# Twelve weight tiles of the tail loaded during the attention, into finished head pairs' values

## The chip, the cores and the metric

One Trainium2 chip, all 8 cores. The kernel computes one encoder block over 1024 tokens; each core makes the output of its own 128 tokens. The metric is device microseconds of the slowest core. Five engines run side by side on a core: PE (TensorE, matmul), PEld (its weight loads), DVE (VectorE), ACT (ScalarE), POOL (GpSimd), with SP (SyncE) issuing most DMAs. Each takes its instructions in the order of the program and waits on semaphores.

## What is computed

The reference, cut to what matters here (`l` is the one layer, `q_full`, `k_full`, `v` come from low-rank projections):

```python
attn = block_attention(q_full, k_full, v).reshape(b, s, MLA_N_HEADS * MLA_V)   # 16 heads
y_mla = attn @ w_mla_out[l]
g_ssm, g_mla = jnp.split(gates, N_BRANCHES, axis=-1)
mixed = (g_ssm * y_ssm + g_mla * y_mla) @ w_out[l]
x = x + rms_norm(mixed, norm_mix_post[l])

hm = rms_norm(x, norm_mlp_pre[l])
ff = jnp.square(jax.nn.relu(hm @ w_up[l])) @ w_down[l]
x = x + rms_norm(ff, norm_mlp_post[l])
```

All is float32. D_MODEL is 1024 and D_FF is 4096.

## The kernel before

**The weight stream.** All weights come as one stream of 173 tiles of 128 x 1024 float32 (512 KB), in the order of use. Class `Weights` moves them. SP loads tile n into a ring of raw buffers (`load`, L163); ACT copies it, rounded, into a hi buffer (`split_hi`, L175, the copy at L185), DVE subtracts that from the raw tile into a lo buffer (`split_lo`, L187, L189), and PE multiplies three times, hi by hi, hi by lo and lo by hi (`three`, L197 to L201). Semaphore `lo_done` counts tiles whose lo part is made, which also frees the raw buffer; `used` counts tiles that PE has finished, which frees the hi and lo buffers. There are 5 raw buffers and 4 hi and lo buffers until the tail. The tail makes the rings longer (`deepen`), to 15 raw and 6 hi and lo buffers, from tile `T_DEEP` = `T_OUT` on.

**Numbers of the tiles.** Key tiles 91 and 92 (`T_K`), w_mla_out 93 to 100 (`T_MLA`), w_out 101 to 108 (`T_OUT`), the feed-forward block 109 to 172 (`T_FF` to `T_END`), eight groups of 8 tiles in the order up 0, up 1, down 0, up 2, down 1, up 3, down 2, down 3.

**Attention** (`stage_attention`). The values of all heads are made first, `values_hi` and `values_lo`, each [128, 8 token blocks, 1024], in 16 pieces of 512 columns (ACT L1308, DVE L1364). Then 8 head pairs are run in a software pipeline written out by hand. For pair j PE makes the scores of head 2j (`scores`), transposes the probabilities of the head before (`turn_p`), makes keys of the next pair (`keys`), the scores of head 2j+1, and the product of probabilities and values of pair j-1 (`probs_v`, which signals `pv_mm`). DVE takes the maximum of a head's scores (`maximum`), ACT the exponential, DVE the reciprocal of the sum, POOL multiplies by it (L1247). Keys and transposed probabilities are split into hi and lo like the weights. Three w_mla_out tiles are split among the pairs (`EARLY`), three more at the end, and PE runs four of the eight tiles (`attended`, `MLA_EARLY` = 4) around the last heads' work. SP loads tiles 77 to 100 in this stage, each as `lo_done` frees a raw buffer, and then has nothing to do. The stage ends with a barrier of all engines (L1132 in the waits).

**Tail** (`stage_tail`). SP issues tiles 101 to 110, which need no wait, then the two norm rows and x, then tile 111 and so on, each when a raw buffer is free. PE does w_mla_out tiles 97 to 100 by column halves, so that DVE can mix the first half (`mix`, gates and the other branch) while PE does the second; the mixed rows are transposed (`turn(MIX)`, L1867) and multiplied by w_out, whole tiles 101 to 104 and then 105 to 108 by halves. Then comes the norm between the two blocks. ACT squares the product (L1721), a root follows, DVE weighs the product with the post row (`weigh`, L1798), again with the row of the next norm (`weigh_again`, L1803), and forms `mixed` = weighted product x root + x row (L1831), which PE transposes (`turn(HM)`) for the feed-forward block. POOL has made x times the row (L1709). Behind that DVE adds the residual to x (L1836), whose own norm is needed only at the first relu. In ACT's and DVE's queues this block of work stands behind the splits of tile 111 (`after_tile(T_FF - 1)`: the order is written out, with tiles split 4 ahead of PE), and the split of tile 112 stands behind it. The 64 feed-forward tiles follow, with four groups of transposes between them, and a last norm.

## Time and profile before

| | us |
|---|---|
| median of 3 runs | 802.64 (800.62 to 804.68) |
| profiled execution, time | 806.82 |
| profiled execution, span of the slowest core (core 0) | 804.9 |
| spans of the others | 790.6 to 801.0 |
| PE busy | 740.5 (92%) |
| DVE busy | 609.5 (76%) |
| ACT busy | 424.1 (53%) |
| DMA queue q1 | 100.61 MB, 40% of 16 engines' span |

The engine figures are shares of the span of core 0. A busy PE is not PE at its peak, since its matmuls are pipelined. The share of busy time is a mean over stages with different limits, so what a change in one stage is worth must be read in that stage. In the page's slices each digit is a tenth of the slice. In a timeline row the number in square brackets is the time for which the engine had been idle, and the name behind the arrow is what ended it.

### The profile page before, as it was taken

How to read it: one execution, taken by the hardware profiler on the slowest of the kernel's cores; microseconds unless marked ns; L12 is line 12 of the kernel's file. 1: busy time of each engine (PE TensorE's matmuls, PEld its weight loads, DVE VectorE, ACT ScalarE, POOL GpSimd, SP SyncE). 2: the span in 40 equal slices, each digit the busy share in tenths (PEclk: the TensorE clock that was granted, in tenths of full speed). 3: DMA queues.
4: the chain of work that ended last, by engine and by line, in shares of the span. 5: the costliest groups of instructions: out<-in, count | busy, mean ns of one | idle time of the engine just before them, and what ended most of it. 6: DMA issues, size and time to landing. Idle time of an engine off the chain costs nothing. (4 is left out here: it accounts for less than half of the span.)

```text
span 804.9 us, 10283 instructions; the slowest of 8 cores (790.6 to 804.9 us)
## 1 busy us (share of the span) xinstructions
PE 740.5 (92%) x3824; PEld 615.9 (77%) x3824; DVE 609.5 (76%) x781; ACT 424.1 (53%) x616; POOL 194.1 (24%) x271
## 2 busy tenths in 40 slices
PE   3999999999999999999999997997899997499996
PEld 3997788888888888888888766885677775278885
DVE  4643998788797777967878586787687776589996
ACT  5634255644434334344443555765576654378874
POOL 1000122507152171522716581200212210100000
PEclk9999999999999999999999998999999999799999
DMA  8725113121303212052131367449010008999993
GB/s 249 227 51 151 53 53 104 53 106 53 98 28 105 72 53 99 28 157 73 53 99 35 103 189 237 135 133 297 4 53 26 2 0 251 318 339 319 341 318 125
DMA packets 29585, 104.40 MB, mean 130 GB/s; under 512 B 3936, under 2 KB 4320, under 8 KB 29408
## 3 DMA queue, kind: packets, MB, share of 16 engines
q1 hardware_dynamic: 28512, 100.61, 40.0%
q0 software_dynamic: 1024, 3.15, 1.5%
q8 instruction: 30, 0.49, 0.3%
q14 instruction: 19, 0.16, 0.1%
HBM read 102.17 MB, written 1.57 MB: 129 GB/s over the span
## 5 line engine op out<-in xcount | busy, mean ns | idle before, releaser
L189 DVE TENSOR_TENSOR w_lo<-w_raw,w_hi 128x1024 fp32r<-128x1024 f32 x117 | 150.1, 1311 | 66.3 <-ACT w_hi L185 65.7
L199 PE MATMUL proj<-hT_hi,w_hi 128*128 128x512 f32 x384 | 154.9, 403 | 3.8 <-DVE w_lo L189 2.6
L185 ACT ACTIVATE w_hi<-w_raw 128x1024 fp32r<-128x1024 f32 x117 | 120.1, 1056 | 61.4 <-PE proj L201 33.3
L200 PE MATMUL proj<-hT_lo,w_hi 128*128 128x512 f32 x384 | 151.7, 395 | 0.0
L201 PE MATMUL proj<-hT_hi,w_lo 128*128 128x512 f32 x384 | 150.9, 393 | 0.0
L739 DVE SCALAR_TENSOR_TENSOR conv_sum<-conv_in,vec,conv_sum 128x1024 f32<-128x1024 f32 x96 | 129.4, 1348 | 3.4
L199 PEld LDWEIGHTS proj<-hT_hi,w_hi 128*128 128x128 f32 x384 | 72.2, 188 | 20.6 <-DVE w_lo L189 3.0
L201 PEld LDWEIGHTS proj<-hT_hi,w_lo 128*128 128x128 f32 x384 | 72.2, 188 | 16.6
L200 PEld LDWEIGHTS proj<-hT_lo,w_hi 128*128 128x128 f32 x384 | 72.3, 188 | 15.4
L524 POOL TENSOR_TENSOR conv_in<-conv_in,vec 128x14 f32<-128x14 f32 x48 | 12.3, 257 | 240.4 <-ACT conv_in L631 240.4
L682 ACT ACTIVATE conv_sum<-conv_sum 128x1024 f32<-128x1024 f32 x24 | 25.5, 1061 | 81.9 <-DVE conv_sum L739 81.9
L544 POOL TENSOR_TENSOR x_weighted<-x_tok,state_weights_selected 128x256 f32<-128x256 f32 x42 | 50.2, 1226 | 3.1 <-DVE state_weights_selected L895 3.1
L1247 POOL TENSOR_SCALAR probs<-probs,soft_rden 128x1024 f32<-128x1024 f32 x16 | 18.0, 1124 | 119.8 <-DVE soft_rden L1383 119.8
L631 ACT ACTIVATE conv_in<-proj 128x512 f32<-128x512 f32 x48 | 25.9, 591 | 37.8 <-PE proj L201 36.7
L734 DVE TENSOR_SCALAR conv_sum<-conv_in,vec 128x1024 f32<-128x1024 f32 x24 | 22.0, 915 | 28.9 <-POOL conv_in L526 28.8
L189 DVE TENSOR_TENSOR w_lo<-w_raw_more,w_hi 128x1024 fp32r<-128x1024 f32 x32 | 37.8, 1221 | 1.2 <-ACT w_hi L185 0.9
L834 DVE SCALAR_TENSOR_TENSOR states<-ps_state,vec,states 128x256 f32<-128x256 f32 x72 | 31.4, 478 | 8.4 <-PE ps_state L1060 7.8
L185 ACT ACTIVATE w_hi<-w_raw_more 128x1024 fp32r<-128x1024 f32 x32 | 32.5, 1055 | 3.5 <-DMA w_raw_more<-in_stream 2.9
L541 POOL TENSOR_TENSOR x_weighted<-x_tok,state_weights 128x256 f32<-128x256 f32 x28 | 27.6, 1017 | 8.0 <-PE ps_state L1057 8.0
L1364 DVE TENSOR_TENSOR kT_lo<-ps_k,kT_hi 64x512 fp32r<-64x512 f32 x30 | 20.6, 688 | 8.9 <-ACT kT_hi L1259 8.2
L980 PEld LDWEIGHTS turned<-ident,conv_sum 128*128 128x128 f32 x192 | 22.3, 141 | 3.8 <-issue 0.7
L980 PE MATMUL turned<-ident,conv_sum 128*128 128x128 f32 x192 | 24.9, 272 | 0.3 <-ACT x_tok L622 0.3
(378 smaller groups left out, 1762.1 us busy)
## 6 DMA issues: line engine op xcount, KB each, us to landing
w_raw<-in_stream SPq DMA_DIRECT2D x123, 512.0 KB, 5.1
w_raw_more<-in_stream SPq DMA_DIRECT2D x50, 512.0 KB, 16.3
n_x<-in_x SPq DMA_DIRECT2D x8, 512.0 KB, 9.0
group_rows<-in_rows POOLq DMA_DIRECT2D x8, 256.0 KB, 4.3
scratch_y<-y_off POOLq DMA_DIRECT2D x8, 128.0 KB, 3.3
probs<-scratch_y SPq DMA_DIRECT2D x1, 1024.0 KB, 8.1
n_row<-in_rows SPq DMA_DIRECT2D x1, 512.0 KB, 7.5
gate_ssm<-in_rows SPq DMA_DIRECT2D x1, 512.0 KB, 7.0
```

Of the source, the lines that this page charges most:

```text
L185: self.nc.scalar.activation(self.hi_of(n)[:], self.raw_of(n)[:], ACT.Copy).then_inc(self.hi_done, 1)
L189: self.nc.vector.tensor_tensor(self.lo_of(n)[:], self.raw_of(n)[:], self.hi_of(n)[:].bitcast(F32), ALU.subtract).then_inc(self.lo_done, 1)
L199: pe.matmul(out, a[0], b[0], start=start, stop=False)
L200: pe.matmul(out, a[0], b[1], start=False, stop=False)
L201: return pe.matmul(out, a[1], b[0], start=False, stop=stop)
L541: last = nc.gpsimd.tensor_tensor(heads(xs[pair_of(n) % len(xs)][:, d, :]), heads(x_tok[:, p, :]), per_head(w_tab[:, d, p, group_heads(g)]) ...
L544: last = nc.gpsimd.tensor_tensor(heads(xs_at(n)), heads(x_tok[:, p, :]), per_head(w_sel[:, p, group_heads(g)]), ALU.mult)
L631: nc.scalar.activation(pad[:, h * TT // 2:(h + 1) * TT // 2, EDGE:EDGE + P], proj[(2 * u + h) % 3][:].rearrange("p (t c) -> p t c", t=TT / ...
L682: nc.scalar.activation(acc[u % 2][:], acc[u % 2][:], ACT.Silu).then_inc(feat_done, 1)
L739: last = nc.vector.scalar_tensor_tensor(out=to, in0=source(k), scalar=vec[:, ch + k:ch + k + 1], in1=to, op0=ALU.mult, op1=ALU.add)
L834: last = nc.vector.scalar_tensor_tensor(out=states[:, d, :], in0=product_at(p), scalar=scalar, in1=states[:, d, :], op0=ALU.mult, op1=ALU.add)
L980: last = pe.transpose(turned[:, p * P:(p + 1) * P], acc[u % 2][:, p, :], ident[:])
```

## The change

Twelve raw tiles of the tail (104 to 115) get their buffers in space that, during the attention, holds the values. The values get a layout in which a head pair's hi and lo parts are adjacent, as large as two weight tiles. When PE has finished `probs_v` of pair j (`pv_mm` at j+1), for j from 0 to 5, SP loads two tiles into that pair's space (`load_ahead`). The space of the last two pairs becomes the tail's four additional hi and lo buffers. `T_DEEP` moves to tile 104, so tiles 101 to 103 go through the 5 old raw buffers and are loaded at the end of the attention; the raw ring of the tail has 17 buffers instead of 15. The hi and lo rings change at tile 101 as before (`T_HALVES`).

PE runs a fifth w_mla_out tile in the attention, behind the last `probs_v`; the tail begins with three by halves. In the first pair DVE's maximum of head 1 moves behind a key split, and PE transposes the probabilities of head 0 before making the second half of the next keys. In the tail x and the two rows are loaded first. POOL has a second operation, the product of the two norm rows; DVE weighs the w_out product directly with that for the next norm and weighs the second half for the residual only after the split for the feed-forward block. The last row's buffer is shared with the post row's, and the scratch tile of the squares with `mixed`.

```diff
--- before.py
+++ after.py
@@ -91,14 +91,17 @@
 T_MLA = T_K + 2
 T_OUT = T_MLA + KT
 T_FF = T_OUT + KT
-T_DEEP = T_OUT
+T_HALVES = T_OUT
+T_DEEP = T_OUT + 3
+TILE_BYTES = 4 * KT * P
+SHARED_AT = 229344 - 16 * TILE_BYTES
 FF_ORDER = ("up", 0), ("up", 1), ("down", 0), ("up", 2), ("down", 1), ("up", 3), ("down", 2), ("down", 3)
 T_END = T_FF + KT * len(FF_ORDER)
 SLOT_FIRST = (0, 2, 5)
 SLOT_COUNT = (2, 3, 1)
 RAW = 5
 HL = 4
-RAW_MORE, HL_MORE = 10, 2
+RAW_MORE, HL_MORE = 12, 2
 RAW_DEEP, HL_DEEP = RAW_MORE + RAW, HL_MORE + HL
 AHEAD = 4
 
@@ -150,16 +153,17 @@
         return self.raw[n % RAW] if n < T_DEEP else self.raw_deep[(n - T_DEEP) % RAW_DEEP]
 
...
     def load(self, queue, n):
         if n < T_DEEP:
@@ -172,15 +176,19 @@
                 queue.wait_ge(self.lo_done, n - RAW_DEEP + 1)
             queue.dma_start(self.raw_deep[m % RAW_DEEP][:], self.stream[n]).then_inc(self.deep_loaded[m % RAW_DEEP], 16)
 
+    def load_ahead(self, queue, n, slot):
+
+        queue.dma_start(slot, self.stream[n]).then_inc(self.deep_loaded[n - T_DEEP], 16)
+
     def split_hi(self, act, n):
         if n < T_DEEP:
             act.wait_ge(self.loaded[n % RAW], 16 * (n // RAW + 1))
         else:
             m = n - T_DEEP
             act.wait_ge(self.deep_loaded[m % RAW_DEEP], 16 * (m // RAW_DEEP + 1))
-        if HL <= n < T_DEEP:
+        if HL <= n < T_HALVES:
             act.wait_ge(self.used, n - HL + 1)
-        elif n >= T_DEEP + HL_MORE:
+        elif n >= T_HALVES + HL_MORE:
             act.wait_ge(self.used, n - HL_DEEP + 1)
         self.nc.scalar.activation(self.hi_of(n)[:], self.raw_of(n)[:], ACT.Copy).then_inc(self.hi_done, 1)
 
@@ -1141,7 +1149,7 @@
         w, kvtok, qlat, ident, sine, cosine, attT = (keep[n] for n in ("w", "kvtok", "qlat", "ident", "sine", "cosine", "attT"))
         partial, y_stat = keep["partial"], keep["y_stat"]
         latT, qlatT = parts("latT", [P, 2, SEQ]), parts("qlatT", [P, 2, P])
-        v = parts("values", [P, TT, A_HEADS * VD])
+        v = keep["values"]
         kT = [parts(f"kT{s}", [P, SEQ]) for s in range(2)]
         qT = [parts(f"qT{s}", [P, 2 * P]) for s in range(2)]
         probs = sb("probs", [P, 2, SEQ])
@@ -1204,7 +1212,10 @@
 
         def v_at(i, part):
             half, p = divmod(i, TT)
-            return v[part][:, p, half * HALF:(half + 1) * HALF]
+            return v[:, half * PAIRS // 2:(half + 1) * PAIRS // 2, part, p * P:(p + 1) * P]
+
+        def by_pair(bank):
+            return bank.rearrange("p (j c) -> p j c", j=PAIRS // 2)
 
         def wait_v(engine, i):
 
@@ -1224,7 +1235,16 @@
         def _(sp):
             sp.wait_ge(keep["y_out"], 16 * GROUPS)
             sp.dma_start(y, ap["y"]).then_inc(y_in, 16)
-            for n in range(T_V + RAW - 1, T_OUT):
+            for n in range(T_V + RAW - 1, T_MLA + RAW):
+                w.load(sp, n)
+            for j in range(PAIRS):
+                if j in EARLY:
+                    w.load(sp, T_MLA + RAW + EARLY[j])
+                if j < RAW_MORE // 2:
+                    sp.wait_ge(pv_mm, j + 1)
+                    for slot in (2 * j, 2 * j + 1):
+                        w.load_ahead(sp, T_DEEP + slot, keep["raw_ahead"][slot][:])
+            for n in range(T_MLA + KT, T_DEEP):
                 w.load(sp, n)
 
         @block.gpsimd
@@ -1305,7 +1325,7 @@
             nc.scalar.activation(y_root[:], y_stat[:], ACT.Sqrt).then_inc(y_rooted, 1)
...
-                nc.scalar.activation(v_at(i, 0), V_BANKS[i % 4], ACT.Copy).then_inc(v_hi, 1)
+                nc.scalar.activation(v_at(i, 0), by_pair(V_BANKS[i % 4]), ACT.Copy).then_inc(v_hi, 1)
...
@@ -1410,7 +1430,7 @@
             nc.vector.reciprocal(y_root[:], y_root[:]).then_inc(y_rstd, 1)
             for i in range(2 * TT):
                 dve.wait_ge(v_hi, i + 1)
-                minus(v_at(i, 1), V_BANKS[i % 4], v_at(i, 0)).then_inc(v_lo, 1)
+                minus(v_at(i, 1), by_pair(V_BANKS[i % 4]), v_at(i, 0)).then_inc(v_lo, 1)
...
@@ -1449,8 +1469,10 @@
                 inverse(2 * j)
                 if more:
                     split_k(j + 1, 0, 0)
+                if j == 0:
+                    split_k(j + 1, 0, 1)
                 maximum(2 * j + 1)
-                if more:
+                if more and j:
                     split_k(j + 1, 0, 1)
                 inverse(2 * j + 1)
                 if j in EARLY:
@@ -1530,7 +1552,7 @@
                 for t in range(t0, t1):
                     if t % (TT // 2) == 0:
                         pe.wait_ge(pt_lo, 4 * j + 3 + t // (TT // 2))
-                    last = three(pe, ps_o[:, 0:2 * P], [u[:, t, j * P:(j + 1) * P] for u in v], [u[:, t, :] for u in pT],
+                    last = three(pe, ps_o[:, 0:2 * P], [v[:, j, n, t * P:(t + 1) * P] for n in range(2)], [u[:, t, :] for u in pT],
                                  t == 0, t == TT - 1)
                 if t1 == TT:
                     last.then_inc(pv_mm, 1)
@@ -1619,17 +1641,20 @@
                 scores(2 * j + 1)
                 if j:
                     probs_v(j - 1, 0, PV_FIRST)
+                if j == 0:
+                    turn_p(0)
                 if more:
                     keys(j + 1, 1)
                 if j:
                     probs_v(j - 1, PV_FIRST, TT)
-                turn_p(2 * j)
+                    turn_p(2 * j)
             for n in range(2):
                 attended(n)
             turn_p(A_HEADS - 1)
             for n in range(2, MLA_EARLY):
                 attended(n)
             probs_v(PAIRS - 1, 0, TT)
+            attended(MLA_EARLY)
 
 
 def stage_tail(nc, ap, keep, sem):
@@ -1644,13 +1669,14 @@
         def parts(name, shape):
             return [sb(f"{name}_{n}", shape, F32R) for n in ("hi", "lo")]
         w, ident, attT, partial = (keep[n] for n in ("w", "ident", "attT", "partial"))
-        w.deepen([sb(f"w_raw_more{s}", [P, D_MODEL]) for s in range(RAW_MORE)],
-                 *([sb(f"w_{n}_more{s}", [P, D_MODEL], F32R) for s in range(HL_MORE)] for n in ("hi", "lo")))
+        w.deepen(keep["raw_ahead"], *keep["parts_ahead"])
         gate_mla, gate_done = keep["gate_mla"], keep["gate_done"]
-        x, post_row, pre_row, last_row = (sb(f"tail_{n}", [P, D_MODEL]) for n in ("x", "post_row", "pre_row", "last_row"))
+        x, post_row, pre_row = (sb(f"tail_{n}", [P, D_MODEL]) for n in ("x", "post_row", "pre_row"))
+        last_row = post_row
         mixT, hmT, ffT = parts("mixT", [P, KT, P]), parts("hmT", [P, KT, P]), parts("ffT", [P, D_FF // P, P])
         ff = [sb(f"ff{s}", [P, D_MODEL]) for s in range(2)]
-        mixed, weighted, junk = sb("mixed", [P, D_MODEL]), sb("weighted", [P, D_MODEL]), sb("tail_junk", [P, D_MODEL])
+        mixed, weighted = sb("mixed", [P, D_MODEL]), sb("weighted", [P, D_MODEL])
+        junk = mixed
         stat, root = sb("tail_stat", [P, 3, 2]), sb("tail_root", [P, 3])
         mixed_x, mixed_w = ff[1], ff[0]
         acc = [keep["wide"]] + [ps(f"tail_acc{n}", [P, D_MODEL]) for n in (1, 2)]
@@ -1686,16 +1712,15 @@
 
         @block.sync
         def _(sp):
-            for n in range(T_OUT, T_OUT + RAW_MORE):
-                w.load(sp, n)
             def load_row(row, at, done):
                 sp.dma_start(row[:], ap["rows"][at:at + D_MODEL].partition_broadcast(P)).then_inc(done, 16)
 
+            sp.dma_start(x[:], ap["x"][0:P, :]).then_inc(x_in, 16)
+            load_row(pre_row, R_MLP_PRE, row_in)
             load_row(post_row, R_POST, row_in)
-            load_row(pre_row, R_MLP_PRE, row_in)
-            sp.dma_start(x[:], ap["x"][0:P, :]).then_inc(x_in, 16)
-            for n in range(T_OUT + RAW_MORE, T_END):
+            for n in range(T_DEEP + RAW_MORE, T_END):
                 w.load(sp, n)
+            sp.wait_ge(weighted_done, 2)
             load_row(last_row, R_MLP_POST, last_in)
             for h in range(2):
                 sp.wait_ge(out_done, h + 1)
@@ -1707,6 +1732,8 @@
             pool.wait_ge(row_in, 32)
             pool.wait_ge(x_in, 16)
             nc.gpsimd.tensor_tensor(mixed_x[:], x[:], pre_row[:], ALU.mult).then_inc(mixed_x_done, 1)
+            pool.wait_ge(mixed_x_done, 1)
+            nc.gpsimd.tensor_tensor(pre_row[:], pre_row[:], post_row[:], ALU.mult).then_inc(mixed_x_done, 1)
 
         @block.scalar
         def _(act):
@@ -1792,15 +1819,10 @@
                 chained(nc.vector.tensor_tensor(mixed[:, cs], acc[0][:, cs], gate_mla[:, cs], ALU.mult))
                 nc.vector.tensor_tensor(mixed[:, cs], mixed[:, cs], partial[:, cs], ALU.add).then_inc(mixed_done, 1)
 
-            def weigh(n, h, row):
+            def weigh(n, h, row, to=weighted, done=weighted_done):
                 cs = half_columns(h)
                 dve.wait_ge(squared, 2 * n + h + 1)
-                nc.vector.tensor_tensor(weighted[:, cs], acc[2][:, cs], row[:, cs], ALU.mult).then_inc(weighted_done, 1)
-
-            def weigh_again(h):
-                cs = half_columns(h)
-                dve.wait_ge(weighted_done, h + 1)
-                nc.vector.tensor_tensor(mixed_w[:, cs], weighted[:, cs], pre_row[:, cs], ALU.mult).then_inc(mixed_w_done, 1)
+                nc.vector.tensor_tensor(to[:, cs], acc[2][:, cs], row[:, cs], ALU.mult).then_inc(done, 1)
 
             for n in range(T_MLA + HL + 2, T_END):
                 w.split_lo(dve, n)
@@ -1817,20 +1839,20 @@
                 if n == after_tile(T_FF - 1):
                     dve.wait_ge(row_in, 32)
                     dve.wait_ge(x_in, 16)
+                    dve.wait_ge(mixed_x_done, 2)
+                    weigh(0, 0, pre_row, mixed_w, mixed_w_done)
                     weigh(0, 0, post_row)
-                    weigh_again(0)
                     mean(0)
-                    weigh(0, 1, post_row)
+                    weigh(0, 1, pre_row, mixed_w, mixed_w_done)
                     inverse(0)
-                    dve.wait_ge(mixed_x_done, 1)
                     for h in range(2):
-                        if h:
-                            weigh_again(h)
                         cs = half_columns(h)
                         dve.wait_ge(mixed_w_done, h + 1)
                         nc.vector.scalar_tensor_tensor(out=mixed[:, cs], in0=mixed_w[:, cs], scalar=root[:, 0:1], in1=mixed_x[:, cs],
                                                        op0=ALU.mult, op1=ALU.add).then_inc(hm_done, 1)
                     split(HM)
+                    weigh(0, 1, post_row)
+                    dve.wait_ge(weighted_done, 2)
                     for h in range(2):
                         cs = half_columns(h)
                         nc.vector.scalar_tensor_tensor(out=x[:, cs], in0=weighted[:, cs], scalar=root[:, 0:1], in1=x[:, cs],
@@ -1888,22 +1910,22 @@
                         c = FF_TURN.index(n)
                         turn(FF0 + c, ff[c % 2], ff_done, (c + 1, c + 1))
 
-            def by_column_halves(to, left, at, first, start, split=None):
+            def by_column_halves(to, left, at, first, start, split=None, begin=HK):
 
                 for h in range(2):
-                    for i in range(HK, KT):
+                    for i in range(begin, KT):
                         pe.wait_ge(w.lo_done, first + i + 1)
                         if split is not None and h == 0 and i == HK:
                             pe.wait_ge(t_lo, 2 * split + 2)
                         last = half_tile(to, left, at, first, i, h, start, True)
                         if h:
                             last.then_inc(w.used, 1)
-                        if first == T_MLA and h and i == HK + 1:
+                        if first == T_MLA and h and i == KT - 2:
                             turn(MIX, mixed, mixed_done, (1, 2), (0,))
                     if h == 0:
                         last.then_inc(half_done, 1)
 
-            by_column_halves(acc[0], attT, 0, T_MLA, False)
+            by_column_halves(acc[0], attT, 0, T_MLA, False, begin=MLA_EARLY + 1)
             product(acc[2], mixT, 0, T_OUT, True, False, MIX, HK)
             by_column_halves(acc[2], mixT, 0, T_OUT, False, MIX)
             turn(HM, mixed, hm_done, (1, 2))
@@ -1945,6 +1967,14 @@
                 keep["hT"] = [sb(f"hT_{n}", [P, KT, HC], F32R, hidden) for n in ("hi", "lo")]
...
+            ctx.enter_context(nc.sbuf_tensor("values_and_tiles", [P, 2 * PAIRS * D_MODEL], F32, side="right"))
+
+            def shared(name, slot, shape, dt):
+                return nc.alloc_sbuf_tensor_at(name, shape, dt, offset=SHARED_AT + slot * TILE_BYTES)
+            keep["values"] = shared("values", 0, [P, PAIRS, 2, D_MODEL], F32R)
+            keep["raw_ahead"] = [shared(f"w_raw_ahead{n}", n, [P, D_MODEL], F32) for n in range(RAW_MORE)]
+            keep["parts_ahead"] = [[shared(f"w_{part}_ahead{n}", RAW_MORE + HL_MORE * i + n, [P, D_MODEL], F32R) for n in range(HL_MORE)]
+                                   for i, part in enumerate(("hi", "lo"))]
             keep["attT"] = [ctx.enter_context(nc.sbuf_tensor(f"attT_{n}", [P, KT, P], F32R, side="right")) for n in ("hi", "lo")]
             keep["wide"] = ctx.enter_context(nc.psum_tensor("wide_bank", [P, SEQ], F32))
             keep["partial"] = ctx.enter_context(nc.sbuf_tensor("merge_partial", [P, D_MODEL], F32, side="right"))
```

## Rows read from the trace of the kernel before

**Rows 1.** page, part 2: DMA busy share, 40 slices of 20.1 us

```profile
DMA  8725113121303212052131367449010008999993
```

**Rows 2.** windows, core 0: us, busy us (instructions) by engine, clock, DMA share, GB/s

```profile
690.00:700.00 10.00, 0.87 (x4) 0.38 (x2) 2.21 (x4) 3.70 (x7) 2.34 (x1) 0.71 1.02 327
```

**Rows 3.** timeline, PE, core 0, tail: start us, us, what, [idle before <-releaser]

```profile
664.23 0.47 PE L199 MATMUL wide_bank<-w_hi,attT_hi 128*128 128x512 f32 x1 [1.56 <-PEq L1132]
674.15 1.12 PE L1867 MATMUL tail_turned<-ident,mixed 128*128 128x128 f32 x4 [4.04 <-DVE mixed L1793]
676.34 0.63 PE L199 MATMUL wide_bank<-w_hi,attT_hi 128*128 128x512 f32 x1
677.40 0.39 PE L199 MATMUL tail_acc<-w_hi_more,mixT_hi 128*128 128x512 f32 x1
690.26 0.39 PE L200 MATMUL tail_acc<-w_lo_more,mixT_hi 128*128 128x512 f32 x1
690.48 0.39 PE L201 MATMUL tail_acc<-w_hi_more,mixT_lo 128*128 128x512 f32 x1
702.09 1.11 PE L1867 MATMUL tail_turned<-ident,mixed 128*128 128x128 f32 x4 [11.22 <-DVE mixed L1831]
711.14 0.50 PE L199 MATMUL wide_bank<-w_hi,hmT_hi 128*128 128x512 f32 x1 [0.61 <-DVE w_lo L189]
```

**Rows 4.** timeline, ACT, core 0, the tail

```profile
670.33 1.06 ACT L185 ACTIVATE w_hi_more<-w_raw_more 128x1024 fp32r<-128x1024 f32 x1 [4.07 <-DMA w_raw_more<-in_stream]
695.81 1.06 ACT L185 ACTIVATE w_hi<-w_raw 128x1024 fp32r<-128x1024 f32 x1 [6.96 <-DMA w_raw<-in_stream]
696.89 1.28 ACT L1735 ACT_TABLE_LOAD   x1
```

**Rows 5.** chain that ended last, last weight tile: start us, us, what

```profile
793.24 1.07 ACT w_hi L185
```

**Rows 6.** timeline, DVE, core 0, around the stage boundary

```profile
658.72 2.36 DVE L189 TENSOR_TENSOR w_lo<-w_raw,w_hi 128x1024 fp32r<-128x1024 f32 x2
665.35 2.36 DVE L189 TENSOR_TENSOR w_lo<-w_raw,w_hi 128x1024 fp32r<-128x1024 f32 x2 [1.45 <-ACT w_hi L185]
672.68 0.69 DVE L1792 TENSOR_TENSOR mixed<-wide_bank,gate_mla 128x512 f32<-128x512 f32 x1
```

**Rows 7.** page, part 6: issues, KB each, median us to landing

```profile
w_raw<-in_stream SPq DMA_DIRECT2D x123, 512.0 KB, 5.1
```

**Rows 8.** timeline, core 5, ACT then PE, the norm before the feed-forward block

```profile
681.92 1.06 ACT L185 ACTIVATE w_hi<-w_raw 128x1024 fp32r<-128x1024 f32 x1 [3.72 <-DMA w_raw<-in_stream]
688.20 1.12 PE L1867 MATMUL tail_turned<-ident,mixed 128*128 128x128 f32 x4 [6.14 <-DVE mixed L1831]
```

**Rows 9.** timeline, PE, core 0, the first head pair

```profile
569.98 0.50 PE L199 MATMUL ps_k<-latT_hi,w_hi 128*128 128x512 f32 x1 [3.20 <-DVE kT_lo L1364]
```

**Rows 10.** timeline, ACT, core 0: a contiguous and a four-piece write of 512 columns

```profile
525.56 0.60 ACT L1308 ACTIVATE values_hi<-ps_s 128x512 fp32r<-128x512 f32 x1 [1.16 <-PE ps_s L201]
573.54 0.60 ACT L1279 ACTIVATE pT_hi<-ps_pt 128x512 fp32r<-128x512 f32 x1 [0.26 <-PE ps_pt L1521]
```

**Rows 11.** timeline, core 0, POOL and DVE at one time, then L1709 alone

```profile
582.48 1.13 POOL L1247 TENSOR_SCALAR probs<-probs,soft_rden 128x1024 f32<-128x1024 f32 x1 [2.62 <-DVE soft_rden L1383]
583.17 1.51 DVE L189 TENSOR_TENSOR w_lo<-w_raw,w_hi 128x1024 fp32r<-128x1024 f32 x1 [0.78 <-ACT w_hi L185]
693.89 2.34 POOL L1709 TENSOR_TENSOR ff<-tail_x,tail_pre_row 128x1024 f32<-128x1024 f32 x1 [39.79 <-DMA tail_x<-in_x]
```

**Rows 12.** timeline, core 5, POOL L1709 begun while DVE made a w_lo

```profile
680.15 2.68 POOL L1709 TENSOR_TENSOR ff<-tail_x,tail_pre_row 128x1024 f32<-128x1024 f32 x1 [33.72 <-DMA tail_x<-in_x]
```

**Rows 13.** span and clock of the cores

```profile
core 0: 804.9 us, clock 0.982
core 1: 800.4 us, clock 0.984
```

**Rows 14.** timeline, SP, core 1, start of the tail

```profile
662.51 5.67 SPq L173 DMA_DIRECT2D w_raw_more<-in_stream  x10
```

11 lines of the change are left out of this document (6 added, 5 removed).

## The prediction, made before the changed kernel was run

> **What bounds the kernel now.** I read the slices of the page, then windows over the last 250 us, then the timelines of PE, ACT, DVE and SP across the boundary between attention and tail; the spans of the cores come in where the sum is set against the median. The reader is to see three things. First, the slices: the DMA engines rest from 563 us to 664 us, while the attention runs, and then stand at 9 tenths or more until 785 us [rows 1]. Second, the windows: at 690 to 700 us PE is busy 0.87 of 10 us while the DMA share is 1.02 [rows 2]: the tail starts short of weights. Third, the idle times of PE in the tail [rows 3]: 1.56 us at the boundary, 4.04 us before the first transpose, 11.22 us before the transposes of the norm. ACT takes the weight tiles in order, and its rows say why: the first tail tile (101) came after 4.07 us of waiting, and tile 111, which its queue has ahead of the norm's squares, after 6.96 us [rows 4]. From 711.14 us PE runs the 61 tiles from 112 on. A tile is six matmuls of 512 columns that start 0.227 us apart (two neighbours: 690.26 and 690.48, [rows 3]), 1.36 us in all. Delivery is slower: tile 111 is taken as it lands at 695.81 us [rows 4], the last (172) at 793.24 us [rows 5], 61 tiles in 97.4 us, 1.60 us each.
>
> **The sum, on core 0, step by step.** After the change tiles 104 to 115 are in before the tail. Tiles 101 to 103 are issued as the parts of 96, 97 and 98 are made. DVE ends those of 97 and 98 at 659.9 and 661.1 us [rows 6], so the last of the three has over 10 us until its use; the median from issue to landing is 5.1 us [rows 7].
>
> (a) Boundary. The fifth output tile costs PE 1.36 us and stands after the last head pair, where PE idles 1.56 us while ACT and DVE finish that pair [rows 3]. It is hidden; without that cover it would cost 1.36 us. The tail starts at 664.2 us as before.
>
> (b) To the merge. DVE makes the parts of 99 and 100 until 667.7 us [rows 6]. Tile 101 needs no wait, so it follows at once (1.2 us), then the first mix (two operations of 0.7 us, the first in [rows 6]): 670.4 us, where the first transpose stood at 674.15 us [rows 3]. From transpose to first w_out tile took 3.25 us, in which six matmuls of the last w_mla_out tile ran at the lower clock behind the 4 us pause (0.63 us for one that takes 0.39 us, [rows 3]), 1.2 us more than at full clock; without the pause I take 2.1 us, four transposes and then ACT's and DVE's copies. The w_out product starts at 672.5 us instead of 677.40 us: 4.9 us gained.
>
> (c) The w_out product took 13.5 us (677.40 to 690.87 us), paced by DVE's parts rather than by arrivals, and keeps it: end at 685.9 us.
>
> (d) The norm. Tile 111's hi part takes the place of tile 105's, freed 2.0 us before the product's end, and takes 1.06 us. The square-root table follows (1.28 us) and the first transpose came 5.2 us after that load began (696.89 to 702.09 us, [rows 3, 4]). This makes 685.9 - 0.8 + 5.1 = 690.2 us, a pause of 4.3 us in place of 11.22 us. Core 5 is a natural trial: its tile 111 came earlier and its pause was 6.14 us [rows 8]. There the split ran until 0.9 us after the product's end, here until 0.8 us before it: 6.14 - 1.7 = 4.4 us. Weighing with one product row made by POOL saves a DVE operation of 0.7 us, but on the second half only. Gain so far 11.9 us.
>
> (e) Resumption. Tile 112 ran 9.05 us after that transpose (711.14 - 702.09). The weighing of the second half for x now stands ahead of the residual, 0.7 us, of which 0.3 us is won back by the earlier second transpose: 9.45 us, so 699.6 us. Gain 11.5 us.
>
> (f) The stream. 61 tiles of 1.36 us and four groups of transposes of 0.9 us are 86.8 us; it took 88.2 us (711.14 to 799.35 us), the rest lying in waits for the last tiles. Gain 12.9 us. Is supply enough? The buffers hold 17 tiles. During the norm they fill up to tile 128 (three rows and 13 tiles from 664.2 us, 16 x 1.6 = 26 us). After 699.6 us DMA needs 44 x 1.6 = 70 us for the rest, while the last is needed 60 x 1.42 = 85 us later, less 3 us for ACT and DVE. Less 5 us for a landing this leaves 7 us.
>
> (g) First head pair. PE waits 3.20 us for the second half of the keys [rows 9], behind a maximum on DVE. Moving the maximum behind the split frees the keys, but the probabilities' transposes now come first on PE, and the second exponential, behind the maximum, starts 1.5 us later on ACT, ahead of the next key split. I get from -1.5 to +0.5 us and take -0.3 us.
>
> (h) Values in a new layout. The 16 copies on ACT and 16 on DVE write four pieces of 128 columns. ACT writes such pieces for pT in 0.60 us, as long as a contiguous copy [rows 10]. Cost nothing, either way. SP passes its waits for finished pairs long before it must issue 101.
>
> (i) POOL. It has two operations of 2.34 us in the tail, one of them new. Before, L1709 ran at 693.89 us [rows 11], while DVE idled. Now x and two rows are the tail's first loads, so POOL starts near 671 us, just where DVE's parts pace PE. DVE's w_lo that began 0.69 us into a POOL operation took 1.51 us instead of 1.22 us [rows 11]; the other way round POOL took 2.68 instead of 2.34 us [rows 12]. Bounds: nothing, if they fall between DVE's waits, and 2 x 2.34 = 4.7 us, if each holds up a part in full. DVE has some half of its work there in operations that read two SBUF tensors; I take 2.0 us, inside both ends. That this is a hold rather than a slowdown is what the Trainium skill says (page "SBUF — State Buffer", section "SBUF: two separate sides"): the pair of ports is an exclusive lock and the loser blocks for the whole instruction. The trace agrees in both directions. By the page the sum goes to the upper end, by the one row it would be about 1 us.
>
> Sum for the profiled execution: 804.9 - 12.9 - 0.3 + 2.0 = 793.7 us of span; with the 1.9 us between its span and its time (806.8) 795.6 us. But that execution was 4.2 us above the median of 802.64 us, and core 0 was its straggler: core 1 had 800.4 us [rows 13]. The new tail no longer hangs on arrivals, so each core needs the same time from its start: 793.7 + 0.3 - 664.2 = 129.8 us. Core 1, which started the tail at 662.5 us [rows 14], then ends at 792.0 us, or 793.9 us as a time. Its 802.3 us before is near the median. **I forecast 794.0 us.**
>
> **The rivals.** (1) Supply binds again. For it: PE wants a tile every 1.42 us with the transposes, delivery gives one in 1.60 us, and the margin is 7 us at the end. Against it: the 17 tiles in hand. If delivery took 1.85 us per tile it would come 11 us later and the stream would end 4 us later: 798 us. (2) POOL's two operations miss DVE altogether, and the first pair gives its 1.5 us: 791 us; with the gain that core 0 alone shows, 789 us. (3) POOL and DVE exclude each other in full: each of POOL's two operations stops a part on DVE from its start to its end, and each stop goes through to PE: 794.0 + 4.7 - 2.0 = 796.7 us. For it speaks that both rows show the later engine held; against it, that DVE's operations of 1.2 us can as well hold POOL. This is the outcome by the rule of the Trainium skill named above. (4) The front of the tail gains little: the norm's pause stays at core 5's 6.1 us and the merge waits as before, because tiles 101 to 103 still come late. Then about 5 us of the 12.9 us are left, with POOL's hold 3 us: 799.5 us. Against it speak the landing times. (5) Slower than before, by one mechanism: the clock. After its pauses PE ran at the lower level: 690 to 700 us has 0.71 of full clock [rows 2], and behind the pause of 4 us too a matmul took 0.63 us in place of 0.39 us [rows 3]. All short pauses stay, and if after one of them the clock stayed at 1.2 GHz into the stream, each us there would cost half a us. The gain of 8.6 us is gone after 17 us of that, and at 26 us the kernel is at 807 us. Against it: behind every pause of this trace the clock was back within 6 us.
>
> **How the numbers follow.** Forecast 0.60 (792 to 796 us); rival 1, 0.07; rival 2, 0.14; rival 3, 0.08; rival 4, 0.08; rival 5, 0.03. The range runs from rival 2's lower value to just short of rival 4: 788.5 to 798.8 us. A measurement of this kernel can tell about 0.5%, 4 us, from no change, so faster means below 798.6 us: forecast and rivals 1 to 3, 0.89; within, rival 4, 0.08; slower 0.03.
>
> **What would show it.** PE's idle time before the norm's transposes falls from 11.2 us to 4 to 6 us, and that before the first transpose from 4.0 us to below 1 us. ACT shows no wait for DMA in the tail, DMA engines rest some us around the norm, and from tile 112 to the end PE takes 87 us. w_lo operations of over 2 us near 673 us show the hold. The slices show the DMA engines at work from 583 us to 645 us. The forecast is wrong if ACT still waits for tiles, if the tail starts later than 664 us, or if DVE falls behind in the stream.

## The result, and the profile after

| | before | after |
|---|---|---|
| median, us | 802.36 (800.62 to 809.14, 6 runs) | 798.67 (796.67 to 800.85, 6 runs) |
| ratio, 95% interval | | 0.9944 (0.9921 to 0.9966) |
| profiled execution, time and span of the slowest core, us | 806.82, 804.9 (core 0) | 796.67, 794.8 (core 5) |

The change is faster by 0.56%, little more than the 0.5% that can be told from no change: 3.7 us between the medians, 4.5 us by the ratio, where 8.6 us were forecast. The median lies 4.7 us above the forecast and inside the range, which ended at 798.8 us, by 0.1 us. Busy times hardly moved; the slices of the page show that the transfers did. They answer to [rows 1]:

```profile
PE 741.8 (93%) x3824; PEld 617.3 (78%) x3824; DVE 611.5 (77%) x781; ACT 423.0 (53%) x616; POOL 196.7 (25%) x272
DMA  8705113121221212223122156629223317759990
```

From 556 to 656 us (slices 29 to 33, of 19.9 us each) the DMA engines now stand at 1 to 3 tenths instead of 0 or 1, and from 656 to 715 us at 5 to 7 tenths instead of 8 or 9. The timeline of SP, core 5 (start us, us of issuing, what), shows the first and the last of the twelve loads (neighbouring rows are merged, so x4 is two pairs) and the first loads of the tail:

```profile
583.79 0.80 SPq L181 DMA_DIRECT2D w_raw_ahead<-in_stream  x2
...
632.05 12.41 SPq L181 DMA_DIRECT2D w_raw_ahead<-in_stream  x4
656.15 4.82 SPq L172 DMA_DIRECT2D w_raw<-in_stream  x3
663.81 0.33 SPq L1718 DMA_DIRECT2D tail_x<-in_x  x1
```

The timeline of PE, core 5, answers to [rows 3]:

```profile
663.87 0.47 PE L207 MATMUL wide_bank<-w_hi,attT_hi 128*128 128x512 f32 x1 [0.32 <-PEq L1140]
666.27 0.50 PE L207 MATMUL wide_bank<-w_hi,attT_hi 128*128 128x512 f32 x1 [1.47 <-DVE w_lo L197]
...
668.22 0.63 PE L207 MATMUL wide_bank<-w_hi,attT_hi 128*128 128x512 f32 x1
...
673.29 0.46 PE L207 MATMUL tail_acc<-w_hi_ahead,mixT_hi 128*128 128x512 f32 x1 [0.80 <-DVE mixT_lo L1804]
...
678.35 0.50 PE L207 MATMUL tail_acc<-w_hi,mixT_hi 128*128 128x512 f32 x1 [1.26 <-DVE w_lo L197]
...
692.54 1.97 PE L1889 MATMUL tail_turned<-ident,mixed 128*128 128x128 f32 x8 [4.16 <-DVE mixed L1851]
...
701.44 0.50 PE L207 MATMUL wide_bank<-w_hi,hmT_hi 128*128 128x512 f32 x1 [0.16 <-DVE w_lo L197]
```

The 1.56 us at the boundary are 0.32 us, but PE now waits 1.47 us for the lo part of tile 99 right behind it. The 4.04 us before the merge's transposes are gone, and the 11.22 us before the norm's are 4.16 us. The new pause of 1.26 us inside the w_out product is POOL's. Its timeline and DVE's, core 5, at that place:

```profile
672.04 2.39 POOL L1734 TENSOR_TENSOR ff<-tail_x,tail_pre_row 128x1024 f32<-128x1024 f32 x1 [18.28 <-DMA tail_post_row<-in_rows]
674.50 2.71 POOL L1736 TENSOR_TENSOR tail_pre_row<-tail_pre_row,tail_post_row 128x1024 f32<-128x1024 f32 x1
```

```profile
673.06 0.68 DVE L1819 TENSOR_TENSOR mixed<-wide_bank,gate_mla 128x512 f32<-128x512 f32 x1
673.77 1.20 DVE L1820 TENSOR_TENSOR mixed<-mixed,merge_partial 128x512 f32<-128x512 f32 x1
674.89 3.40 DVE L197 TENSOR_TENSOR w_lo<-w_raw,w_hi 128x1024 fp32r<-128x1024 f32 x1
678.22 0.68 DVE L1804 TENSOR_TENSOR mixT_lo<-tail_turned,mixT_hi 128x512 fp32r<-128x512 f32 x1
```

The w_lo begins 0.39 us into POOL's second operation and ends 1.08 us after it (678.29 and 677.21 us): 3.40 us for an operation of 1.22 us. The operation at 673.77 us, both of whose inputs lie in SBUF, is held too (1.20 instead of 0.69 us); the one at 673.06 us, which reads PSUM (`wide_bank`), runs beside POOL at its usual 0.68 us.

**All cores.** The comparisons below use the lengths of the tail's stages, read from the PE timeline of every core of a profiled execution: tail start to first w_out tile; the w_out product; the norm's pause; first norm transpose to first transpose of the feed-forward block; from there to the end. Means over the cores, us:

| | to w_out | w_out | pause | to ff transposes | to the end | tail |
|---|---|---|---|---|---|---|
| before | 12.0 | 13.6 | 9.0 | 21.4 | 81.4 | 137.4 (134.1 to 140.6) |
| after | 8.7 | 16.1 | 4.2 | 21.5 | 80.9 | 131.3 (130.1 to 132.2) |
| before again (e1) | 12.1 | 13.6 | 8.4 | 21.5 | 80.2 | 135.9 (133.6 to 137.8) |
| after again (e2) | 8.7 | 16.2 | 4.2 | 21.5 | 80.9 | 131.4 |

In many executions one or more pairs of cores had a granted clock near 0.95 or lower and a longer span, so beside each ratio, which goes by the slowest core, stands the mean span of all cores with a clock above 0.975 in the timed runs, with a standard error that takes the cores as independent ("equal cores"). On the chip of e1 to e7 and e11 the kernel before stood at 794.8 ± 0.5 us by this measure.

### The profile page after: what moved, and what is told of

It is laid out like the page before. It is cut to its first block and busy times, and to the rows that moved or that the text cites. A ratio compares the mean times of both kernels' runs of the same rounds, so it can differ in the third digit from the quotient of the medians.

```text
span 794.8 us, 10286 instructions; the slowest of 8 cores (786.5 to 794.8 us)
## 1 busy us (share of the span) xinstructions
PE 741.8 (93%) x3824; PEld 617.3 (78%) x3824; DVE 611.5 (77%) x781; ACT 423.0 (53%) x616; POOL 196.7 (25%) x272
## 5 line engine op out<-in xcount | busy, mean ns | idle before, releaser
L197 DVE TENSOR_TENSOR w_lo<-w_raw_ahead,w_hi 128x1024 fp32r<-128x1024 f32 x33 | 38.9, 1218 | 1.6 <-ACT w_hi L193 1.5
L193 ACT ACTIVATE w_hi<-w_raw_ahead 128x1024 fp32r<-128x1024 f32 x33 | 33.1, 1053 | 3.8 <-PE tail_acc L209 3.4
```

Of the source, the lines that this page charges most:

```text
L193: self.nc.scalar.activation(self.hi_of(n)[:], self.raw_of(n)[:], ACT.Copy).then_inc(self.hi_done, 1)
L197: self.nc.vector.tensor_tensor(self.lo_of(n)[:], self.raw_of(n)[:], self.hi_of(n)[:].bitcast(F32), ALU.subtract).then_inc(self.lo_done, 1)
```

## The experiments

### Both kernels again

e1 is the kernel before and e2 the kernel after, unchanged.

> The kernel before, unchanged, for the spans of all its cores in several executions. Theory A (the slowest core's late start decides): the eight spans differ from execution to execution as in the profiled one, mean of the eight near 799 us, slowest 1 to 6 us above it; the tail of a core, from its start to the end, takes 134 to 141 us. Theory B (the profiled execution was a rare one): the mean of the eight spans is 795 to 797 us in most executions, so that the changed kernel's 792 us is only 3 to 5 us below it. Ratio 1.00 within its interval under both.

> The changed kernel, unchanged, for a second estimate beside the same runs of before. If the tail of each core is 6 us shorter (137.4 us before, 131.3 us after, means over the cores of the profiled executions) and nothing else differs, the ratio is 0.992. If the slowest core's start in the tail comes later than before, it is 0.995 to 0.998 and the starts in the profile lie later than the 656 to 664 us of before.

Measured: e1 1.0008 (0.9993 to 1.0023), 794.4 us on equal cores; e2 0.9957 (0.9922 to 0.9992), 791.3 ± 0.6 us. The comparison finds no difference where there is none, and the change gives 3.5 us on equal cores. Of e1's two theories the second holds: the cores of the profiled execution of before had a mean span of 799.1 us, on the slow side of what the kernel does. The tail is shorter by 4.5 us (135.9 to 131.4), one execution of each. On the cores above a clock of 0.975 alone, four of e1 and two of e2, it is 135.1 and 131.8 us, 3.3 us less. The ratio of e2 falls in the second branch of its expectation, but not for the reason given there: the tail starts at 656.9 to 670.2 us in e1 and at 656.5 to 670.2 us in e2.

### What the loads bring

e5 drops the loads during the attention and issues the twelve in the tail, behind x and the rows. e11 does the same for tiles 101 to 103 as well, ahead of x, so nothing of the tail is loaded early.

```diff
-                if j < RAW_MORE // 2:
-                    sp.wait_ge(pv_mm, j + 1)
-                    for slot in (2 * j, 2 * j + 1):
-                        w.load_ahead(sp, T_DEEP + slot, keep["raw_ahead"][slot][:])
...
             load_row(post_row, R_POST, row_in)
+            for slot in range(RAW_MORE):
+                w.load_ahead(sp, T_DEEP + slot, keep["raw_ahead"][slot][:])
```

> The changed kernel without its loads into the values' space during the attention: the twelve tiles are issued at the start of the tail, behind x and the two rows. All else stays, tiles 101 to 103 in the attention too. Theory A (the twelve tiles ahead are what the gain is made of): the norm's pause goes back to 7 us or more and ACT waits for tiles; 4 to 6 us longer than the changed kernel. Theory B (tiles 101 to 103 and the longer ring are enough): tile 111 comes some 25 us after the tail's start, just about when its buffers are free, and the stream is supplied to within 3 us; 0 to 3 us longer.

> The changed kernel with no tile of the tail loaded in the attention at all: 101 to 103 at the tail's start, then x and the rows, then the twelve. All edits of order stay. Theory A (of all early loads, the three ordinary tiles 101 to 103 are worth most): beside the kernel without load ahead alone (0.5 us longer than the changed one) a further 3 to 4 us longer, with a wait of 3 to 4 us before the first mix and of 3 to 5 us more in the norm. Theory B (the gain came from the order of the tail's work): 0 to 1 us longer than that kernel.

Measured: e5 0.9985 (0.9946 to 1.0025), 791.7 ± 0.6 us on equal cores; e11 1.0068 (1.0025 to 1.0112), 795.7 ± 0.7 us. The stages of e5 are 8.4, 16.9, 4.2 to 5.4 us, those of e11 11.5, 17.9, 4.6 us. ACT's timeline of e5, core 4, whose tail starts at 670.21 us, shows that it does wait for tiles:

```profile
681.64 1.06 ACT L193 ACTIVATE w_hi<-w_raw_ahead 128x1024 fp32r<-128x1024 f32 x1 [0.43 <-DMA w_raw_ahead<-in_stream]
684.47 1.06 ACT L193 ACTIVATE w_hi<-w_raw_ahead 128x1024 fp32r<-128x1024 f32 x1 [1.77 <-DMA w_raw_ahead<-in_stream]
```

That these waits cost so little is put down here to POOL, which stands in DVE's way in the same stretch, so that what is waited for both counts once; no run takes the loads away with POOL's work gone. In e11 the first wait is the old one of [rows 4]; its core 2 started the tail at 670.08 us:

```profile
676.07 1.06 ACT L193 ACTIVATE w_hi_ahead<-w_raw 128x1024 fp32r<-128x1024 f32 x1 [3.96 <-DMA w_raw<-in_stream]
```

So on equal cores three tiles (101 to 103) bring 4.0 us (795.7 to 791.7, each ± 0.6 or 0.7) and the twelve for which the change is named about 0.4 us, inside the errors. By the stages the twelve bring 0.7 us in the product and 0.3 us in the pause (on one core 1.2 us), by the ratios (0.9985 and 0.9957, with wide intervals) 2.3 us; so their worth is small, but known only to a us or two. With nothing early the kernel is no faster than before (slower by the ratio, 795.7 against 794.8 us on equal cores), so the longer ring, the fifth output tile and the new order bring no more than POOL's hold takes back. Nor is the shorter pause the loads' doing alone: from the tail's start to the norm's transposes e11 takes 34.0 us and e1 34.2 us, and what the pause has lost (8.4 to 4.6 us) the product has gained (13.6 to 17.9 us). For e11 3 to 5 us more had been expected in the norm.

### The small parts

e6 undoes the fifth output tile, e7 the new order of the first head pair on DVE and PE.

```diff
             probs_v(PAIRS - 1, 0, TT)
-            attended(MLA_EARLY)
...
-            by_column_halves(acc[0], attT, 0, T_MLA, False, begin=MLA_EARLY + 1)
+            by_column_halves(acc[0], attT, 0, T_MLA, False, begin=MLA_EARLY)
```

> The changed kernel with four output tiles in the attention, the fifth back in the tail. Theory A (the fifth is hidden behind the last pair's copies): 1 to 1.4 us longer in the tail, since PE has one more tile between start and merge. Theory B (the merge waits for DVE's parts of 99 and 100 and then mix, not for PE): no change, 0 to 0.5 us, since PE idles 1.6 us there anyway; the lower clock after that idle may go away, which would even be 0.5 to 1 us shorter.

> The changed kernel with the first head pair in its old order on DVE and PE. Prediction's step (g): 0.3 us longer (between 1.5 longer and 0.5 shorter). Theory B (the new order costs time where the clock is lower: from the merge of the SSM branch to the tail's start 110.5 us in the changed kernel beside 109.7 us before, on cores of like clock): 0.5 to 1 us shorter, and that stretch back at 109.7 us.

Measured: e6 0.9924 (0.9898 to 0.9950), 791.4 ± 0.6 us; e7 0.9971 (0.9919 to 1.0023), 791.0 ± 0.6 us: neither differs from the kernel after (791.3) beyond the errors, so a term of 0.3 us, as the forecast has for the first pair, can't be told here. In e6 the time to the first w_out tile is still 8.6 us: with four tiles PE is busier, and with five it waits 1.47 us, for DVE's part of tile 99 either way. The fifth tile is hidden, and it brings no gain.

### POOL's two products

e3 goes back to one product on POOL, with DVE weighing twice. e4 keeps both but makes POOL wait until tile 108 has its lo part, so that both fall behind the w_out splits.

```diff
             pool.wait_ge(x_in, 16)
+            pool.wait_ge(w.lo_done, T_FF)
```

> The changed kernel with POOL's product of the two norm rows undone (DVE weighs twice again, as before). Theory A (that product holds the w_lo of tile 103 for 2.2 us, and PE feels all of it): from the tail's start to the end of the w_out product 22.0 to 22.5 us in place of 24.5 us; the norm's pause as before 4.2 to 4.4 us; 1.5 to 2.3 us shorter in all. Theory B (the hold is absorbed by another wait): product end within 0.5 us of the changed kernel, time equal. Since x times its row still runs on POOL near 8 us after the start, a hold of up to 0.5 us stays under A.

> The changed kernel, with POOL's two operations held until DVE has made the lo part of tile 108. Theory A (POOL's operations hold DVE): no w_lo in the tail over 1.6 us near 673 us, the w_out product ends 2.2 to 2.7 us earlier from the tail's start (22 us in place of 24.5 us), and the whole is 2 to 2.5 us shorter. Theory B (the long w_lo costs nothing, since PE waits for something else): product end and time unchanged within 0.5 us. If the operations now delay the norm, its pause grows from 4.2 us to over 5 us.

Measured: e3 0.9936 (0.9898 to 0.9974), 789.5 ± 0.6 us on equal cores, w_out product 14.5 us instead of 16.2 us, so that it ends 23.1 us after the tail's start, where 22.0 to 22.5 us were expected. e4 0.9896 (0.9825 to 0.9966), 790.1 ± 0.8 us; its product takes 13.3 us, but the pause is 6.8 us and the tail 131.1 us, where 2 to 2.5 us less than 131.4 us were expected. The ratio, of three executions, looks better than that, but its interval is wide. DVE, then POOL, in the timeline of e4, core 0:

```profile
688.25 7.85 DVE L197 TENSOR_TENSOR w_lo<-w_raw_ahead,w_hi 128x1024 fp32r<-128x1024 f32 x3
```

```profile
688.51 3.22 POOL L1735 TENSOR_TENSOR ff<-tail_x,tail_pre_row 128x1024 f32<-128x1024 f32 x1 [30.21 <-DVE w_lo_ahead L197]
691.82 3.20 POOL L1737 TENSOR_TENSOR tail_pre_row<-tail_pre_row,tail_post_row 128x1024 f32<-128x1024 f32 x1
```

Three w_lo take 3.50 us undisturbed. Here they take 7.85 us, 4.35 us more, and each POOL operation 0.9 us more than 2.34 us: whichever comes second waits. The 2.8 us that the product lost (16.1 to 13.3) are POOL's, and e4 only moves them: the pause gains 2.6 us. Doing without the row product gives back 1.7 us of them, at a pause of 4.3 us: this part of the change costs more than it saves (789.5 against 791.3 us, each ± 0.6 us).

### The front of the tail, and POOL's work elsewhere

In the kernel after, the splits of tiles 99 and 100 stand behind the stage barrier, and PE waits for them (1.47 us). e9 moves them ahead of it on ACT and DVE. e10 also moves POOL's work out of the tail: x and the two rows are loaded into the first pairs' values, POOL multiplies after heads 7 and 11, and eight tiles instead of twelve are loaded ahead, into a ring of 16 with three buffers of the tail's own.

```diff
-            for n in range(T_MLA + len(EARLY) + 1, T_MLA + HL + 2):
+            for n in range(T_MLA + len(EARLY) + 1, T_OUT):
                 w.split_lo(dve, n)
             split_out(PAIRS - 1)
...
+                if h == 7:
+                    pool.wait_ge(keep["row_in"], 32)
+                    pool.wait_ge(keep["x_in"], 16)
+                    nc.gpsimd.tensor_tensor(mixed_x[:], x_row[:], pre_row[:], ALU.mult).then_inc(keep["mixed_x_done"], 1)
+                if h == 11:
+                    pool.wait_ge(keep["mixed_x_done"], 1)
+                    nc.gpsimd.tensor_tensor(pre_row[:], pre_row[:], post_row[:], ALU.mult).then_inc(keep["mixed_x_done"], 1)
```

> The changed kernel with the hi and lo parts of tiles 99 and 100 made in the attention, behind those of 98, while ACT and DVE wait for the last pair. Theory A (the start of the tail waits for these parts, and then for mix): from the tail's start to the w_out product 5.5 to 6.5 us in place of 8.3 to 9.4 us, and 2 to 3 us shorter in all, if POOL's operations, which do not move, now meet other parts. Theory B (w_out's parts pace the tail from its start): the gain at the merge is given back in the w_out product, 0 to 1 us in all. The last pair's own split may start up to 0.5 us later.

> The kernel with early splits, and in addition x and the two norm rows loaded in the attention into the first pairs' space and POOL's two products made there, between heads; eight weight tiles ahead in place of twelve, 16 raw buffers in place of 17. Theory A (POOL's operations cost the tail 2.5 us wherever DVE's parts pace PE): w_out product 13.3 to 13.5 us in place of 16.2 us, norm's pause 4.2 us, and 2 to 3 us shorter than the kernel with early splits alone; attention unchanged, since DVE's operations there mostly read PSUM. Theory B (the hold only moves): attention 1 to 2.5 us longer, time equal. Against theory of supply: four tiles fewer ahead cost nothing visible.

Measured, on another chip, where before stood at 803.23 us and at 796.0 ± 0.4 us on equal cores, and e12 below, which is after with its space moved by 96 bytes, at 792.4 ± 0.4 us: e9 0.9933 (0.9909 to 0.9957), 790.6 ± 0.4 us; e10 0.9887 (0.9848 to 0.9926), 786.2 ± 0.4 us. The stages, means of the cores: e9 6.0, 17.2, 4.2 us, tail 129.9 us; e10 6.0, 13.3, 4.2 us, tail 125.8 us, on every core within 0.3 us. e9 saves 2.7 us at the front, of which the product gives 1.1 us back: the parts come earlier and meet POOL in full. Against e10 its product is 3.9 us longer in the mean and 5.4 us on core 1 (18.6 us), which is more than the 4.7 us that POOL's two operations take alone; held in turn, they last 3.07 and 3.23 us there. So the front is as expected, and the tail gains 1.4 us instead of 2 to 3 us. Its timeline of DVE, core 3, has the three w_lo of e4 again:

```profile
675.24 7.25 DVE L197 TENSOR_TENSOR w_lo<-w_raw_ahead,w_hi 128x1024 fp32r<-128x1024 f32 x3 [0.26 <-ACT w_hi L193]
```

and e10, core 0, has them undisturbed, while POOL's product runs during the attention, beside DVE operations that read PSUM and keep their time (two take 1.29 us at 657.13 us, with POOL at rest, and at 609.69 us, where POOL works until 610.28 us):

```profile
609.69 1.29 DVE L1399 TENSOR_TENSOR pT_lo<-ps_pt,pT_hi 128x512 fp32r<-128x512 f32 x2
...
657.13 1.29 DVE L1399 TENSOR_TENSOR pT_lo<-ps_pt,pT_hi 128x512 fp32r<-128x512 f32 x2 [0.80 <-ACT pT_hi L1314]
658.56 4.63 DVE L198 TENSOR_TENSOR w_lo<-w_raw,w_hi 128x1024 fp32r<-128x1024 f32 x4
...
673.92 3.50 DVE L198 TENSOR_TENSOR w_lo<-w_raw_ahead,w_hi 128x1024 fp32r<-128x1024 f32 x3 [0.25 <-ACT w_hi L194]
```

```profile
607.90 2.38 POOL L1280 TENSOR_TENSOR mixed_x_ahead<-x_ahead,pre_row_ahead 128x1024 f32<-128x1024 f32 x1
```

PE's timeline, e10, core 0:

```profile
664.18 0.47 PE L208 MATMUL wide_bank<-w_hi,attT_hi 128*128 128x512 f32 x1 [0.32 <-PEq L1141]
...
670.23 0.47 PE L208 MATMUL tail_acc<-w_hi_ahead,mixT_hi 128*128 128x512 f32 x1 [0.81 <-DVE mixT_lo L1808]
...
687.64 1.97 PE L1893 MATMUL tail_turned<-ident,mixed 128*128 128x128 f32 x8 [4.15 <-DVE mixed L1855]
```

It starts the tail 0.3 us later than core 5 of after and stands at the norm's transposes 4.9 us sooner (687.64 and 692.54 us). This version beats both kernels, and by more than the 2 to 3 us over e9 that were expected (4.4 us on equal cores). Its attention pays little for it: from the merge of the other branch to the tail's start the cores take 105.9 us in the mean, 105.6 us in e9.

### The spacing of the matmuls

On six cores of e1 the last stage took 80.0 us, in after it takes 80.9 us. The starts of neighbouring matmuls on the hi and lo buffers `w_hi_more` and `w_lo_more` are 0.227 us apart (108 pairs from the norm on, e1, core 2), on `w_hi_ahead` and `w_lo_ahead` 0.233 us (108 pairs, core 5). PE's timeline of after, core 5:

```profile
721.27 0.39 PE L208 MATMUL tail_acc<-w_lo_ahead,ffT_hi 128*128 128x512 f32 x1
721.50 0.39 PE L209 MATMUL tail_acc<-w_hi_ahead,ffT_lo 128*128 128x512 f32 x1
721.73 0.39 PE L207 MATMUL tail_acc<-w_hi_ahead,ffT_hi 128*128 128x512 f32 x1
721.97 0.39 PE L208 MATMUL tail_acc<-w_lo_ahead,ffT_hi 128*128 128x512 f32 x1
```

The shared space begins 96 bytes past a multiple of 128. e12 moves it to the multiple; e13 is e10 with the same edit.

```diff
-SHARED_AT = 229344 - 16 * TILE_BYTES
+SHARED_AT = 229344 - 16 * TILE_BYTES - 96
```

> The changed kernel with the shared space 96 bytes lower, so that the tiles in it begin at a multiple of 128 bytes instead of at 96 bytes past one. Theory A (PE streams tiles slower from those places): in the feed-forward block matmuls on hi and lo parts in these buffers start 0.227 us apart as the others do (0.233 us in the changed kernel), and from the first feed-forward transpose to the end it takes 80.0 to 80.3 us in place of 80.9 us. Theory B (something else in the stream): 80.9 us as before it.

> The former kernel with the shared space aligned to 128 bytes as well. If the three corrections add up: tail from start to end 125 to 126 us (131.4 us in the changed kernel, 135.9 us in the kernel before), ratio to the kernel before 0.985 to 0.988. If they overlap, the gain stays under 1%.

Measured: e12 0.9939 (0.9916 to 0.9961), 792.4 ± 0.4 us on equal cores; e13 0.9886 (0.9858 to 0.9913), 786.7 ± 0.4 us. The last stage takes 81.0 and 81.1 us, and on the shared buffers the starts are still 0.234 us apart (108 pairs, e12, core 0). The theory of the alignment falls. With it e13, expected at 125 to 126 us of tail and a ratio of 0.985 to 0.988, comes out at 126.2 us and just above. What makes these matmuls 3% slower stays open; it is worth about 0.8 us.

## Why the prediction was right in direction and twice too large

**Step by step, core 5 of after beside the forecast for a core:**

| step | forecast, us | core 5 | mean |
|---|---|---|---|
| (a), (b) tail start to w_out | 8.3 | 9.4 | 8.7 |
| (c), (i) w_out product with POOL's hold | 13.5 + 2.0 | 15.1 | 16.1 |
| (d) pause | 4.3 | 4.2 | 4.2 |
| (e) first norm transpose to tile 112 | 9.45 | 8.9 | |
| (f) tile 112 to the end of the span | 92.3 | 93.3 | |
| tail | 129.8 | 130.9 | 131.3 |

The 92.3 us are what is left of 129.8 us: the 86.8 us of (f) and the last norm.

**(a)** held: the tail starts when the attention ends, 105.8 us after its merge in after and 105.7 us in before, means of all cores. **(b)** held on five cores of eight (8.3 us) and missed by 1.1 us on three. The forecast wrote the lower clock off with the pause of 4 us, but the pause of 1.47 us can be enough; in e9 and e10, which lack it, no core fell (6.0 to 6.1 us on all sixteen). Windows of core 5 (the number ahead of the last two is the clock) show half of full clock, 1.2 GHz, for 3.3 us behind it, and the matmul at 668.22 us has the 0.63 us of [rows 3]:

```profile
668.20:671.50 3.30, 3.30 (x12) 2.60 (x10) 2.81 (x4) 0.00 (x0) 0.00 (x0) 0.50 0.83 303
```

**(c)** held: 13.3 us without POOL in the way (e4, e10), 13.5 us forecast. **(d)** held to 0.1 us, though before's mean was 9.0 us and not the 11.22 us of core 0. **(e)** was 0.55 us better. **(f)** is 1.0 us longer: PE's stream takes 87.8 us (701.44 to 789.23 us) instead of 86.8 us. Supply is not why, as the forecast said: neither in after nor in e10 does PE wait for tiles there (from 705 to 780 us it is busy 75.00 of 75 us in both):

```profile
705.00:780.00 75.00, 75.00 (x345) 61.67 (x344) 70.17 (x65) 58.63 (x64) 0.00 (x0) 1.00 0.89 295
```

That is e10, core 0. The wider spacing accounts for most of it. Nothing is seen of **(g)** and **(h)**: e7 shows no difference, though it can't tell 0.3 us, and the copies into four pieces take 0.60 us as in [rows 10]:

```profile
523.55 0.60 ACT L1328 ACTIVATE values<-wide_bank 128x512 fp32r<-128x512 f32 x1
```

**(i)** was mis-sized in the mean: 2.0 us taken, 2.8 us measured. The hold is a hold, as the forecast read from its two rows: 3.40 us for a w_lo and 7.85 us for three. The rule of the Trainium skill (page "SBUF — State Buffer", section "SBUF: two separate sides"), that the port pair which DVE shares with POOL is an exclusive lock, and that a DVE operation with two SBUF inputs takes it against a POOL operation that reads SBUF, is borne out by this. An operation of DVE that reads one input from PSUM is not held (673.06 us above), so part of POOL's 4.7 us falls on work that does not mind. By the rule with its condition the sum did not have to go to the upper end, as the forecast has it. The forecast took half of DVE's work there to read two SBUF tensors. In the trace before, core 0, it was 3.1 of 4.5 us around the merge; that share of 4.7 us would have been 3.2 us. Of the five operations the mix at 672.68 us ([rows 6], reads `wide_bank`) and the last one below (reads `tail_turned`) take an input from PSUM, the other three have both in SBUF:

```profile
671.42 1.23 DVE L189 TENSOR_TENSOR w_lo_more<-w_raw_more,w_hi_more 128x1024 fp32r<-128x1024 f32 x1 [3.71 <-ACT w_hi_more L185]
...
673.40 0.69 DVE L1793 TENSOR_TENSOR mixed<-mixed,merge_partial 128x512 f32<-128x512 f32 x1
674.01 1.22 DVE L189 TENSOR_TENSOR w_lo_more<-w_raw_more,w_hi_more 128x1024 fp32r<-128x1024 f32 x1
675.93 0.69 DVE L1777 TENSOR_TENSOR mixT_lo<-tail_turned,mixT_hi 128x512 fp32r<-128x512 f32 x1 [0.70 <-ACT mixT_hi L1717]
```

The whole 4.7 us of rival 3 did not come about, nor did the zero of rival 2. The supply of rival 1 and the clock of rival 5 did not decide, the clock only by the 1.1 us of (b). The times of rivals 1 (798) and 4 (799.5) are nearest to the result, yet the mechanisms are refuted. Of rival 1, since PE waits for no tile in the stream; of rival 4, since the pause is 4.2 us and not 6.1 us, and in the tail ACT waits for no tile on any core.

That the time still lies inside the range is luck: its upper end was set by the time of rival 4, whose mechanism did not come about.

**The step that failed is the last of the sum**, from core 0 to the forecast of the median: "Core 1, which started the tail at 662.5 us, then ends at 792.0 us". When every core needs the same time for its tail, the slowest is the one that starts last, not core 1; in after that is core 5 at 663.87 us, 1.4 us later, as in before it was core 0 at 664.2 us. With the forecast's own terms core 1 would have ended at 662.5 + 129.8 = 792.3 us, 794.2 us as a time; the tail's own misses add 1.1 us, so the profiled execution ends at 796.67 us. And this execution is the fastest of six, 2.0 us below their median. The slowest core is another in most of the six (5, 4, 0, and three times 2), so a late core is in every execution and not a trait of core 0; where the others lost their time was not traced. 794.2 + 1.4 + 1.1 + 2.0 = 798.7 us. On the side of before, the tail of a typical core was 135.9 to 137.4 us and not the 140.6 and 137.8 us of cores 0 and 1, so there was less to save: 4.5 to 6.1 us of tail, of which equal cores show 3.5 us. On cores of like clock in e1 and e2 the tail gains 3.3 us, which agrees, but these are six cores; what becomes of the rest of 4.5 to 6.1 us is open.

**What made the gain** is not what the change is named for. The three tiles issued as 96 to 98 are finished bring nearly all of it (4.0 us on equal cores); the twelve ahead of time bring about 0.4 us there, with an error of 0.9 us, while POOL holds the same parts back. e10 uses part of the room for x and the rows instead: with the holds gone and the splits in time the tail is 5.5 us shorter than after's. Whether its eight tiles ahead add to that is not shown.

## What to carry to other kernels

When a wait for data goes away, look at which engine will work in its place and which second engine starts at the same moment: here the rows came in early enough for POOL to start just where DVE's parts pace PE, and that took back 2.8 us. Give such side work a place where the other engine reads PSUM, as e10 does, and test how few of the early transfers bring the gain before finding space for all. For a kernel on eight cores, forecast the length of a stage from the mean of the cores, and the time from the core that will start it last, in more than one execution if there are several.

## What was not expected of the hardware

A pause of 1.47 us was enough for the lower clock on three of eight cores, and on five it was not: 9.4 and 8.3 us for the same stage. Matmuls of 512 columns on tiles in the shared space start 0.233 us apart instead of 0.227 us, at full granted clock, and 0.234 us with the space at a multiple of 128 bytes instead of 96 past one. And POOL's operations stretch as DVE's do when they come second: 3.22 us instead of 2.34 us (e4).
